# Inverse root mean squares by Ln and Exp on ScalarE in place of Sqrt on ScalarE and a reciprocal on VectorE

**Trace summary.** One profiled execution on the slowest core, in us unless ns is written; L12 is line 12 of the kernel. 1 busy time (PEld: TensorE's weight loads), 2 busy tenths in 40 slices (PEclk: granted clock), 3 DMA queues, 4 the chain that ended last, 5 costly groups with the idle time before them and its releaser, 6 DMA issues.

```text
span 3178.4 us, 42933 instructions
## 1 busy us (share of the span) xinstructions
PE 2986.3 (94%) x17920; PEld 2452.9 (77%) x17920; DVE 1873.8 (59%) x2079; ACT 1359.4 (43%) x1751; POOL 546.0 (17%) x218
## 2 busy tenths in 40 slices
PE   5999888899997999999989998899999799999998
PEld 3979877799896666767659798799999767666765
DVE  3551743223416888898975436432242488989897
ACT  2143220111106777777751332310110477777775
POOL 2314313132321000000024123143323100000000
PEclk8989899999988999999999899899999899999999
DMA  8613465366433989798994334432443198989896
GB/s 231 82 27 67 89 149 167 110 161 163 112 113 117 343 282 339 280 341 285 338 279 72 41 54 76 91 67 40 80 80 113 53 346 303 328 300 328 301 325 237
DMA packets 357650, 580.80 MB, mean 183 GB/s; under 512 B 13712, under 2 KB 148880, under 8 KB 357328
## 3 DMA queue, kind: packets, MB, share of 16 engines
q1 hardware_dynamic: 297488, 501.26, 54.0%
q10 hardware_dynamic: 51808, 56.53, 5.6%
q0 software_dynamic: 8160, 20.26, 2.0%
HBM read 568.54 MB, written 9.45 MB: 182 GB/s over the span
## 4 chain that ended last, share of the span: by engine, by line
PE 76%; DVE 9%; DMA 7%; DVEq 3%; issue 3%; ACT 2%; ACTq 0%; POOL 0%; SPq 0%; POOLq 0%
PE ps L828 27%; PE ps L1315 8%; PE ps L1318 8%; PE ps L1323 8%; PE ps L792 5%; DMA ring<-w_down 3%; DMA ring<-w_gate 2%; PE ps L1232 2%; PE ps L870 2%; DVE w_lo L2250 2%; DVEq L1976 2%; ACT w_hi L1445 1%; PE ps L1091 1%; PE ps L902 1%; PE ps L1008 1%
## 5 line engine op out<-in xcount | busy, mean ns | idle before, releaser
L2250 DVE TENSOR_TENSOR w_lo<-ring,w_hi 128x2048 fp32r<-128x2048 f32 x256 | 584.1, 2287 | 96.4 <-ACT w_hi L1445 96.1
L828 PE MATMUL ps<-h_hi,w_hi 128*128 128x320 f32 x1792 | 561.6, 313 | 23.6 <-DVE mod L2299 19.4
L828 PE MATMUL ps<-h_lo,w_hi 128*128 128x320 f32 x1792 | 556.7, 311 | 0.0
L828 PE MATMUL ps<-h_hi,w_lo 128*128 128x320 f32 x1792 | 556.5, 311 | 0.0
L1445 ACT ACTIVATE w_hi<-ring 128x2048 fp32r<-128x2048 f32 x256 | 487.1, 1910 | 81.8 <-DMA ring<-w_up 27.2
L668 POOL CAST w_hi<-ring 128x2048 fp32r<-128x2048 f32 (+1 forms) x76 | 143.5, 1888 | 1610.3 <-DMA ring<-w_in 1007.3
L1507 ACT ACTIVATE arena<-ps,par 128x640 f32<-128x640 f32 x88 | 70.0, 796 | 712.5 <-PE ps L828 694.3
L828 PEld LDWEIGHTS ps<-h_hi,w_hi 128*128 128x128 f32 x1792 | 339.3, 189 | 31.5 <-issue 18.9
L670 POOL TENSOR_TENSOR w_lo<-ring,w_hi 128x2048 fp32r<-128x2048 f32 (+1 forms) x76 | 345.0, 4539 | 28.2 <-issue 27.5
L828 PEld LDWEIGHTS ps<-h_lo,w_hi 128*128 128x128 f32 x1792 | 339.3, 189 | 0.5 <-issue 0.5
L828 PEld LDWEIGHTS ps<-h_hi,w_lo 128*128 128x128 f32 x1792 | 339.0, 189 | 0.0
(11 more groups left out here) (311 smaller groups left out, 5446.4 us busy)
## 6 DMA issues: line engine op xcount, KB each, us to landing
ring<-w_gate SPq DMA_DIRECT2D x128, 1024.0 KB, 6.0
ring<-w_up SPq DMA_DIRECT2D x128, 1024.0 KB, 6.5
ring<-w_down SPq DMA_DIRECT2D x128, 1024.0 KB, 6.8
ring<-w_in SPq DMA_DIRECT2D x64, 1024.0 KB, 13.0
arena<-ada_w ACTq DMA_DIRECT2D x40, 1024.0 KB, 5.4
arena<-ada_w SPq DMA_DIRECT2D x8, 1024.0 KB, 15.6
arena<-biasT ACTq DMA_DIRECT2D x16, 512.0 KB, 6.9
ring<-w_o SPq DMA_DIRECT2D x8, 1024.0 KB, 16.3
```

Of the source, the lines that this page charges most:

```text
L828: last = pe.matmul(ps[:, bank(u) + half, 0:HALF], w[:, k, f0:f0 + P], a[:, k, at], start=(k == 0 and part == 0), stop=(k == KD - 1 and par ...
L2250: dve.tensor_tensor(w_los[g % NW], ring[:, s, :], w_his[g % NW].bitcast(F32), ALU.subtract).then_inc(slot_used[s], 1)
```

**Starting point.**

| | before |
|---|---|
| time, median of 3 runs | 3174.12 us (3173.14 to 3202.1) |
| the profiled execution: its own time, its span | 3180.14 us, 3178.4 us |
| mean granted TensorE clock | 0.956 |
| busy, share of the span: TensorE matmul | 2986.3 us, 94% |
| VectorE | 1873.8 us, 59% |
| ScalarE | 1359.4 us, 43% |
| GpSimd | 546.0 us, 17% |
| chain that ended last: PE, DVE, DMA, DVEq, issue, ACT | 76%, 9%, 7%, 3%, 3%, 2% |
| `tmp` reciprocal of the heads (L1975), 16 of 128x640 | 66.4 us, 4147 ns each |

**Computes.**

```python
D_MODEL = 1024; SEQ = 128; DEC_SEQ = 512; DEPTH = 2      # 128 context and 512 latent tokens
NA_HEADS = 8; NA_HEAD_DIM = 64; NORM_EPS = 1e-6

def rmsnorm(x, g):
    xf = x.astype(jnp.float32)
    y = xf * lax.rsqrt(jnp.mean(xf * xf, axis=-1, keepdims=True) + NORM_EPS)
    return (y * g.astype(jnp.float32)).astype(x.dtype)

def token_mixer(h, ml_state, na_ctx, w_in, b_in, ...):
    p = h @ w_in + b_in
    ...
    nq = head_rms(na_heads(nq), na_q_g)      # head_rms is rmsnorm
    nk = head_rms(na_heads(nk), na_k_g)
    nv = na_heads(nv)
    y_na = na_latent(nq, nk, nv, ...) if latent else na_context(nq, nk, nv)
    ...

# per layer
mix, ... = token_mixer(rmsnorm(xp, norm1_g[l]) * (1 + sc1) + sh1, ...)
xp = xp + gt1 * mix
xp = xp + gt2 * expert_choice_ffn(...)
```

**Change tried.**

`root_mean` and `head_roots` take the logarithm of the mean square (plus epsilon) and then the exponential of minus one half of it, both on ScalarE. The reciprocals on VectorE in `root_x` and `norm_heads` are dropped. In `head_roots`, the four Ln activations now stand together, then one drain, then the four Exp activations, each of which signals one tile; before, each tile was signalled as soon as its own Sqrt had drained. The one-element activation that stands ahead of the second layer's norm is Ln in place of Sqrt. The root of the mLSTM heads and the router's root are as before.

```diff
             def root_mean(l):
                 act.wait_ge(*x_ss.at(l, 1))
-                act.activation(cols(rstd[:, :]), ps[:, 2:4, 0:HALF], ACT.Sqrt, bias=eps[:, :], scale=1.0 / D)\
-                    .then_inc(x_root.sem, 1)
+                act.activation(cols(rstd[:, :]), ps[:, 2:4, 0:HALF], ACT.Ln, bias=eps[:, :], scale=1.0 / D)
+                act.drain()
+                act.activation(rstd[:, :], rstd[:, :], ACT.Exp, scale=-0.5).then_inc(x_root.sem, 1)
...
             def head_roots(l, u0, tmp, scale):
+
                 for i in range(KB):
-                    empty(l, u0 + i, tmp[:, i, :], eps[:, :], ACT.Sqrt, scale)
-                    act.drain()
-                    act.sem_inc(root_ready.sem, 1)
+                    empty(l, u0 + i, tmp[:, i, :], eps[:, :], ACT.Ln, scale)
+                act.drain()
+                for i in range(KB):
+                    act.activation(tmp[:, i, :], tmp[:, i, :], ACT.Exp, scale=-0.5).then_inc(root_ready.sem, 1)
...
                     square_x(l)
-                    act.activation(warm[:, :], eps[:, :], ACT.Sqrt)
+                    act.activation(warm[:, :], eps[:, :], ACT.Ln)
                     root_mean(l)
...
             def root_x(l):
                 dve.wait_ge(*x_root.at(l, 1))
-                dve.reciprocal(rstd[:, :], rstd[:, :])
                 dve.drain()
...
             def norm_heads(l, n0, dst, tmp, gain, tiles=range(KB)):
                 for i in tiles:
                     dve.wait_ge(*root_ready.at(l, n0 + i + 1))
-                    dve.reciprocal(tmp[:, i, :], tmp[:, i, :])
-                    dve.drain()
                     dve.scalar_tensor_tensor(dst[:, i, :], dst[:, i, :], gain(i), tmp[:, i, :], ALU.mult, ALU.mult)\
                         .then_inc(head_normed.sem, 1)
```

**Predicted.** TensorE's projections were taken to hide nearly all reciprocals, leaving exposed the late value stores before the attention and the norm of x. Savings of 11.8 + 4.2 + 4 = 20 us gave 3154 us, range 3145 to 3163 us.

**After the run.** The edit hardly moved the run time (-0.42%).

| | before | after |
|---|---|---|
| time, median of 20 runs each | 3185.81 us (3173.14 to 3202.1) | 3174.75 us (3162.84 to 3189.37) |
| ratio after to before | | 0.9958, 95% interval 0.9943 to 0.9974 |
| the profiled execution: its own time, its span | 3180.14 us, 3178.4 us | 3169.26 us, 3167.4 us |
| mean granted TensorE clock | 0.956 | 0.957 |
| VectorE busy | 1873.8 us | 1793.8 us |

The change makes the kernel faster by 0.42%: by the ratio 13.4 us of 3185.81, with an interval of 8.3 to 18.2 us (the two medians lie 11.1 us apart). The three runs known at the time of the prediction had a median of 3174.12 us; with 17 more runs of the same kernel the median is 11.7 us higher.

A forecast was written before the change was run, and what follows sets the result against it.

The forecast's parts named there:

- main mechanism: Before the attention: earlier norms and value stores let it start at about 365.8 us instead of 371.7, 11.8 us in all.
- the clock's term: TensorE after the idle stretch: its clock may stay up, which would save 5 us per layer; 2 counted, 4 us in all.
- 33 us of reciprocals per layer: VectorE, heads' norms: nearly all of this time was taken as hidden behind TensorE's projections, only the tail exposed.
- The root of x: Norm of x, both layers: a 4.15 us reciprocal gives way to table load and Exp; 2.1 us per layer, 4.2 in all.
- The table loads: ScalarE: 1.28 us each if Ln and Exp need one each; around the heads, behind TensorE, they cost nothing.
- The collision of loads: Earlier stores and loads against the weight stream: 12 us more DMA waiting in each layer would give 3182 us.

**Why the prediction was right in its main mechanism and wrong in the clock's term and in its level.**

The change was forecast to save 20 us and to end at 3154 us; it saved 13.4 us (8.3 to 18.2) and ended at 3174.75 us.

The main cause of the gain is the earlier start of the attention. In the kernel before, the eight norms of the heads end at about 361 us of the first layer, GpSimd's first store waits for all of them, and the two staging buffers of the last values come free only when the stores of values 1 and 2 have landed. The bias addition of value 3 waited 7.94 us for such a store, until 369.95 us, and TensorE idled 6.9 us between its last projection and the attention. After the change the first values' store to DRAM is issued at 356.81 us in place of 363.37 us, and TensorE idles 0.94 us. Three traces have the old heads (Sqrt and reciprocal) in the old order: over their six layers the attention starts 314.0 us after the first projection. In the four traces with the new heads (Ln and Exp) it starts after 308.1 us. That is 5.9 us per layer and 11.8 us in all, just what was forecast. One detail of this step was off: the norms were to be done before the first values arrive, but the last one runs at 353.97 us, behind the additions of values 0 and 1; the stores came early enough all the same.

That this tail, and not the 66 us of reciprocals, is what was exposed is shown by a kernel that kept every Sqrt and every reciprocal. It only moved the addition of value 2 ahead of the last keys' norm, so that three additions stand there in place of two, and the store of `new_k` behind value 2. It started the attention after 307.6 and 308.1 us and took 0.9967 of the time before (0.9954 to 0.998). The rest of the 33 us of reciprocals per layer lay behind TensorE's projections, as forecast.

The root of x was forecast at 2.1 us per layer. In the second layer it gave 2.08 us (from 8.31 to 6.23 us between the root and the first projection), in every trace. In the first layer three traces with the new root have 22.9 to 23.2 us against a mean of 24.7 us in four with the old one, some 1.7 us less. The fourth, the profiled execution of the changed kernel, has 25.0 us and gains nothing. Its chain of waits shows why: it runs through a load of the modulation weights that landed only at 43.65 us, and not through the root.

```profile
25.77 17.89 DMA arena<-ada_w
...
46.70 1.85 DVE h L1804 x4
```

In the other three traces the chain runs through the root and the products that follow it, and these run into GpSimd's split of the first weights. The same collision is in the changed kernel's trace, off the chain. One product of 128x512 elements took 5.01 us, from 40.95 to 45.96 us, beside GpSimd's subtraction from 40.73 to 45.42 us; the other three of that size took 0.74 to 0.75 us:

```profile
L1804 DVE SCALAR_TENSOR_TENSOR h<-x,a,rstd x8: 340/744/5006, 36.2 to 41.0; 128x128 f32<-128x128 f32 x4, 128x512 f32<-128x512 f32 x4
```

(one line of the kernel in the changed run's trace; durations in ns, least, median and greatest over both sizes, then first and last start) and, from GpSimd's timeline of the same run,

```profile
40.73 4.69 POOL L670 TENSOR_TENSOR w_lo<-ring,w_hi 128x2048 fp32r<-128x2048 f32 x1 [0.77 <-issue]
```

The kernel before met the same collision, with one product of 128x128 that took 4.32 us. So this step was right in the second layer; in the first it gave 1.2 us on average over the four traces.

The table loads were forecast rightly: Ln and Exp each load a table, 1.28 us a time, and around the heads they end before TensorE's next tile. The Trainium skill, page "ScalarE: Activation LUTs", section "Table sets: the hidden batching unit", says that a logarithm followed by an exponential needs a single load, because one set holds both; this trace does not agree, with a load at 314.59 us ahead of the Ln and another at 318.80 us ahead of the Exp. The same page, section "What ACT_TABLE_LOAD costs", gives about 1283 ns for the load itself, and the trace agrees with 1.28 us.

The step that failed is the clock. It was counted as a gain of 4 us, 2 us per layer, that TensorE, without the idle stretch, may stay at its higher level of 2.4 GHz; the loads of the attention were thought to take only a part of what this gives. Over all traces the attention is not shorter but 2.1 us longer: 71.6 to 80.9 us in six layers with the old heads in the old order (mean 77.5), 73.7 to 85.0 us in six with the new heads and all waits in place (mean 79.6). The time at half clock hardly fell, from a mean of 24.1 us per attention to 23.2 us.

The first half of the step came true: in the attention's first 15 us the time at half clock fell from 11.0 to 4.0 us on average, and in the changed kernel's first layer the clock stayed at its higher level for 35 us (in its second layer it was at half from 1.3 to 8.1 us). But the rest of the attention lost this again: from 13.1 to 19.2 us at half clock. One reason can be read from the traces. VectorE reads the attention's scores with a table of biases, which is loaded from DRAM step by step. The load on which the middle of the attention waits takes as long as before, 13.3 us before and 13.6 us after in the first layer. VectorE comes to the load sooner and waits longer for it: 0.69 us before, 2.88 us after. With all loads at their full size the longest such wait is 2.5 us on average over four layers with the old heads and 5.1 us over four with the new. And the clock falls there: in 14 layers with this wait, 12 have a stretch of at least 13 us at half clock that begins within 4 us of the wait's end, 35 to 43 us into the attention. In the two others the longest wait was 0.69 and 1.41 us, though one of 1.04 us did have the stretch. With six of the eight bias loads of each layer and the waits for them taken out of the changed kernel, this stretch was gone in both layers, and the attention was 3.6 and 4.5 us shorter.

The time at half clock (1.2 GHz) did not fall even then (14.8 and 25.0 us against 15.7 and 26.0): other stretches came, nearer the attention's start. So neither the idle stretch nor this wait alone sets the total, and what else does is open. The kernel that changed only the order shows the same: its idle stretch was gone too, and it had 35.1 us at half clock per attention. In the second layer the stretch from the attention to the experts also came out longer in all four traces with the new heads (474.9 to 476.6 us against 470.5 to 471.9 in three with the old), with 50.1 to 56.4 us at half clock in it against 41.0 to 46.5; why is open too.

The gains seen in the traces add up to 11.8 + 2.1 + 1.2 = 15.1 us, inside the measured 8.3 to 18.2 us. With the losses taken off, 4.2 us for two longer attentions and 4.8 us for that later stretch of the second layer, some 6 us are left, which is below the interval. One trace of each kernel, with attentions that scatter by 8 us, does not settle the size of the losses.

The larger part of the miss is the level: of the almost 21 us between 3154 and 3174.75 us, 11.7 us come from the forecast's base, a median of 3174.12 us in three runs, where the same kernel had 3185.81 us in twenty. The collision of loads, named as the way to a slower end, came in a small part: 2.6 us more of waiting for a bias load per layer, where 12 us were named.

**What to carry to other kernels.**

Before an expensive instruction is replaced, look at what waits for it last: here 33 us of reciprocals per layer were worth 6 us, all of it through two late stores and their staging buffers, and a change of order bought the same without touching the arithmetic. An idle stretch that a change removes is a gain, but the higher clock that follows should not be counted until a trace shows that the slow stretch has gone and has not just moved. A faster engine comes sooner to its next wait: here a load of 13.6 us, which did not get faster, took part of the gain. Where single runs of a kernel spread by 0.9%, forecast the difference, and let the range cover the level as well.

**What the runs showed of the hardware that was not expected.**

A VectorE product with two tile operands in SBUF took almost seven times as long beside a GpSimd subtraction of two SBUF tiles (5.01 us against 0.74 us for 128x512; in the kernel before, 4.32 us against 0.34 us for 128x128). In the kernel before, the reciprocal beside GpSimd's cast kept its 4.15 us; in the changed kernel a 128x128 product beside the same cast took 2.01 us. So what the change puts in the reciprocal's place was more exposed to GpSimd in these traces than the reciprocal was. The Trainium skill, page "GPSIMD Engine Reference", section "1. Specifications", says that GpSimd shares SBUF interfaces with VectorE and contends with VectorE instructions that have two SBUF inputs; the trace agrees, with the 5.01 us.

The attention's length scatters by about 8 us with no change in its code: in the first layer of the kernel before it took 73.2 us, and in the kernel with only the root of x changed 80.9 us, with 16.5 and 26.3 us at half clock and a longest wait for a bias load of 0.69 and 3.81 us.

A load of 32 KB took as long as one of 512 KB: with the later bias loads cut to 32 KB in the changed kernel, one that was issued beside loads of weights and values landed after 13.95 us, where the changed kernel's load of 512 KB took 13.6 us.
